# Index products spread in pairs among the projections, their sums placed between search rounds, and one tile searched for its smallest scores

### Which function is being tuned?

```python
proj = jnp.einsum('bsd,de->bse', h, w_in[i])
a_q, a_k, a_v, i_q, i_k, i_w, b_q, b_k, b_v = jnp.split(proj, SPLIT_POINTS, axis=-1)
...
rel = jax.nn.relu(jnp.einsum('bthd,bsd->bths', qib, k_idx))
score = jnp.einsum('bth,bths->bts', wb, rel)
score = jnp.where(admissible[None], score, -jnp.inf)
_, sel = lax.top_k(score, n_keep)          # n_keep = 256
...
logits = jnp.einsum('bthd,btkhd->bhtk', qb, k_sel) * attn_scale
prob = jax.nn.softmax(logits, axis=-1)
```

### What was edited?

The four pairs of tile 2 stay together at the head of the list. From tile 3 on, each pair is an entry of its own, with 0 to 4 projection tiles ahead of it (`SPREAD`). 33 projections stand ahead of the last pair and 15 behind it, where 38 and 10 stood ahead of and behind the last tile's products. On VectorE the sums of tile t+1 no longer follow the whole search of tile t: the pair's two sums are placed inside it, behind 1/5, 2/5, 3/5 and 4/5 of its rounds. Tile 2 has 384 keys, so that keeping 256 is dropping 128: its weights are negated, and 16 rounds mark the 128 largest negated scores, on a view in reversed order of columns; inadmissible keys are filled with +3e38 instead of -3e38, and the last comparison is turned round.

```diff
+DROPS = [2]
...
-        BETWEEN = (4, 6, 8, 9, 11)
+        def n_rounds(t):
+            return (P * (t + 1) - NKEEP if t in DROPS else NKEEP) // 8
+
+        def rounds_ahead(t, pair):
+
+            return n_rounds(t - 1) * (pair + 1) // 5
+
+        SPREAD = {3: (0, 2, 0, 1), 4: (0, 2, 1, 2), 5: (1, 3, 1, 2), 6: (1, 4, 1, 2), 7: (2, 4, 2, 2)}
+        mixed = [("index", 2, pair) for pair in range(4)]
         rest = [(g, t) for g in range(2, NGR) for t in range(NT)]
-        mixed = []
-        for t in range(2, NT):
-            mixed.append(("index", t, None))
-            m = BETWEEN[t - 2] if t < NT - 1 else len(rest)
-            mixed += [("project", g, t_) for g, t_ in rest[:m]]
-            rest = rest[m:]
-        assert not rest and sum(BETWEEN) <= 5 * NT
+        for t in range(3, NT):
+            for pair in range(4):
+                m = SPREAD[t][pair]
+                mixed += [("project", g, t_) for g, t_ in rest[:m]]
+                rest = rest[m:]
+                mixed.append(("index", t, pair))
+        mixed += [("project", g, t_) for g, t_ in rest]
...
-                    for u in range(8 * (a - 2), 8 * (a - 1)):
+                    for u in (8 * (a - 2) + 2 * t, 8 * (a - 2) + 2 * t + 1):
                         act.wait_ge(l_rdy, u + 1)
                         if u >= 2:
                             act.wait_ge(rel_used, u - 1)
...
-                    for pair in range(4):
-                        u = 8 * (a - 2) + 2 * pair
-                        if u:
-                            pe.wait_ge(l_act, u)
-                        for c in range(0, n, 512):
...
+                    u = 8 * (a - 2) + 2 * t
+                    if u:
+                        pe.wait_ge(l_act, u)
+                    for c in range(0, n, 512):
+                        e = min(c + 512, n)
+                        for j in range(2):
+                            r = slice(HD * j, HD * j + HD)
+                            m = pe.matmul(lg[j][:, c:e], qiT[r, t, a * P:(a + 1) * P], kiT[r, c:e], start=True, stop=True)
...
-                        dve.tensor_scalar(iws[:, t, :], raw[r % 2][:, HD:HD + 8], WSCALE, None, ALU.mult).then_inc(iw_rdy, 1)
+                        dve.tensor_scalar(iws[:, t, :], raw[r % 2][:, HD:HD + 8], -WSCALE if t in DROPS else WSCALE, None, ALU.mult).then_inc(iw_rdy, 1)
...
-                for h in range(8):
+            def weigh_pair(t, pair):
                 n = P * (t + 1)
+                for h in (2 * pair, 2 * pair + 1):
                     u = 8 * (t - 2) + h
                     dve.wait_ge(l_act, u + 1)
...
+            for pair in range(4):
+                weigh_pair(2, pair)
+            for t in range(2, NT):
+                n = P * (t + 1)
                 dve.wait_ge(rel_used, 8 * (t - 1))
-                link(dve.memset(score[t][0:CH, n - CH:n], FILL))
-                for _ in range(NKEEP // 8):
-                    link(dve.max(m8, score[t]))
-                    link(dve.match_replace(score[t], m8, score[t], TAKEN))
-                link(dve.tensor_scalar(score[t], score[t], 0.5 * (FILL + TAKEN), MASK, ALU.is_gt, ALU.mult))
+                link(dve.memset(score[t][0:CH, n - CH:n], -FILL if t in DROPS else FILL))
+                order_of = score[t][:, ::-1] if t in DROPS else score[t]
+                for i in range(n_rounds(t)):
+                    link(dve.max(m8, order_of))
+                    link(dve.match_replace(order_of, m8, order_of, TAKEN))
+                    for pair in range(4):
+                        if t + 1 < NT and i + 1 == rounds_ahead(t + 1, pair):
+                            weigh_pair(t + 1, pair)
+                link(dve.tensor_scalar(score[t], score[t], 0.5 * (FILL + TAKEN), MASK, ALU.is_lt if t in DROPS else ALU.is_gt, ALU.mult))
```

More of the change, by code:

```diff
@@ L1007, in _ @@
                     n = P * (a + 1)
-                    for pair in range(4):
-                        u = 8 * (a - 2) + 2 * pair
-                        if u:
-                            pe.wait_ge(l_act, u)
-                        for c in range(0, n, 512):
[L1013 to L1018, removed]
+                    u = 8 * (a - 2) + 2 * t
[6 more added lines that the diff above has]
+                            m = pe.matmul(lg[j][:, c:e], qiT[r, t, a * P:(a + 1) * P], kiT[r, c:e], start=True, stop=True)
+                            if e == n:
+                                m.then_inc(l_rdy, 1)
                 else:
@@ L1394, in _ @@
             dve.wait_ge(iw_rdy, NT)
-            for t in range(NT):
+            for t in range(2):
+                link(dve.memset(score[t], 0.0))
+                link(dve.memset(score[t][0:CH, P * (t + 1) - CH:P * (t + 1)], MASK))
+            def weigh_pair(t, pair):
                 n = P * (t + 1)
[L1397 to L1400, removed]
-                for h in range(8):
+                for h in (2 * pair, 2 * pair + 1):
                     u = 8 * (t - 2) + h
```

### Where does the old version spend its time?

How to read it: one execution, slowest core, us unless ns; L and a number is a source line. 1 busy time by engine, 2 the same in 40 slices (tenths; PEclk the granted TensorE clock), 3 DMA queues, 4 the chain that set the end, 5 groups by cost and what they waited for, 6 DMA issues and landing times.

```text
span 2341.9 us, 30877 instructions
## 1 busy us (share of the span) xinstructions
PE 2108.9 (90%) x9070; PEld 1451.0 (62%) x9071; DVE 1619.3 (69%) x2606; ACT 931.7 (40%) x1441; POOL 396.7 (17%) x421
## 2 busy tenths in 40 slices
PE   7978998896889999978899999999999999994997
PEld 4533444344666777744477778888888777783443
DVE  7588999796444555524667786767666777877995
ACT  2211112212233444411157675666555666661111
POOL 0000144341000000000011111111111111113662
PEclk9988999996788999988889999999999999997999
DMA  4201110004222222054269897878776998978772
GB/s 179 99 0 36 36 36 14 23 0 175 90 90 90 91 90 91 8 189 155 90 221 353 311 340 261 313 276 293 293 256 237 326 346 290 344 266 313 262 272 86
DMA packets 92382, 423.92 MB, mean 181 GB/s; under 512 B 17424, under 2 KB 18576, under 8 KB 66832
## 3 DMA queue, kind: packets, MB, share of 16 engines
q1 hardware_dynamic: 53856, 301.24, 35.3%
q0 software_dynamic: 23472, 67.14, 8.9%
q10 hardware_dynamic: 14976, 54.53, 5.7%
HBM read 374.10 MB, written 100.66 MB: 203 GB/s over the span
## 4 chain that ended last, share of the span: by engine, by line
PE 66%; DVE 20%; DMA 6%; issue 4%; ACT 3%; POOL 1%; POOLq 0%; SPq 0%; ACTq 0%; DVEq 0%
PE logit L1214 20%; PE logit L1226 10%; PE acc L985 9%; DVE at L1416 5%; PE logit L1162 5%; DVE at L1415 5%; PE turn L961 4%; PE acc L1064 4%; PE turn L1111 3%; DVE acc L1766 3%; PE logit L1041 3%; PE logit L1080 2%; DMA raw_up<-in_w_exp_up 2%; DMA y_slots<-at 2%; PE logit L1016 1%
## 5 line engine op out<-in xcount | busy, mean ns | idle before, releaser
L985 PE MATMUL acc<-at,at 128*128 128x512 f32 (+1 forms) x1024 | 411.8, 558 | 0.0
L1572 DVE TENSOR_TENSOR lo_up<-raw_up,hi_up 128x1024 fp32r<-128x1024 f32 x256 | 296.5, 1220 | 103.3 <-ACT hi_up L804 103.3
L985 PEld LDWEIGHTS acc<-at,at 128*128 128x128 f32 x1024 | 184.1, 192 | 203.3 <-issue 203.3
L804 ACT ACTIVATE hi_up<-raw_up 128x1024 fp32r<-128x1024 f32 x256 | 249.9, 1048 | 54.4 <-DMA raw_up<-in_w_exp_up 27.4
L755 ACT ACTIVATE at<-turn 128x512 f32<-128x512 f32 (+4 forms) x232 | 122.3, 534 | 282.7 <-PE turn L961 263.1
L1214 PE MATMUL logit<-hi_up,xT_hi 128*128 128x512 f32 x768 | 204.4, 409 | 25.2 <-issue 24.3
L1214 PE MATMUL logit<-hi_up,xT_lo 128*128 128x512 f32 x768 | 195.3, 396 | 0.0
L1214 PE MATMUL logit<-lo_up,xT_hi 128*128 128x512 f32 x768 | 191.0, 391 | 0.0
L961 PE MATMUL turn<-at,at 128*128 128x128 f32 x792 | 137.4, 301 | 56.5 <-DVE at L1323 17.5
L679 POOL COPY at<-idx_all 128x1 uint32 (+1 forms) x99 | 46.2, 467 | 832.4 <-PE turn L1111 721.2
L785 ACT ACTIVATE at<-acc 128x512 f32<-128x512 f32 x64 | 35.3, 551 | 355.8 <-PE acc L985 355.8
(11 more groups left out here) (223 smaller groups left out, 3414.4 us busy)
## 6 DMA issues: line engine op xcount, KB each, us to landing
raw_up<-in_w_exp_gate SPq DMA_DIRECT2D x64, 1024.0 KB, 8.8
raw_up<-in_w_exp_up SPq DMA_DIRECT2D x64, 1024.0 KB, 10.9
raw_dn<-in_w_exp_down SPq DMA_DIRECT2D x64, 1024.0 KB, 7.9
y_slots<-at ACTq DMA_DIRECT2D x104, 512.0 KB
at<-in_w_in SPq DMA_DIRECT2D x7, 2048.0 KB, 7.8
at<-in_x SPq DMA_DIRECT2D x8, 512.0 KB, 8.0
h_emb<-at SPq DMA_DIRECT2D x8, 512.0 KB, 2.6
at<-in_w_o SPq DMA_DIRECT2D x1, 4096.0 KB, 12.9
```

Source lines behind the costliest of these rows:

```text
L804: act.activation(hi[:, h], raw_w[:, h], ACT.Copy).then_inc(hi_rdy, 1)
L985: m = pe.matmul(pa[u % 2][:, 0:n], hT[:, k, t * P:(t + 1) * P], w_sl[g % 2][:, k, 0:n], start=(k == 0), stop=(k == KC - 1))
L1572: dve.tensor_tensor(lo[:, h], raw_w[:, h], hi[:, h], ALU.subtract).then_inc(done, 1)
```

### How fast was the old version?

| | us |
|---|---|
| time, median of 3 runs | 2341.77 (2339.07 to 2343.95) |
| profiled execution, its own time | 2343.56 |
| its span | 2341.9 |
| TensorE matmul busy (PE) | 2108.9 (90%) |
| VectorE busy (DVE) | 1619.3 (69%) |
| ScalarE busy (ACT) | 931.7 (40%) |
| GpSimd busy (POOL) | 396.7 (17%) |
| L1415 MAX8, 192 of them | 171.9 |
| L1416 MATCH_REPLACE8, 192 of them | 168.2 |
| share of the chain of waits at L1415 and L1416 | 5% and 5% |

### Faster or slower?

New time over old: 0.9828, so faster.

The changed kernel took 2301.93 us (median of 4 runs, 2300.75 to 2304.71) against 2342.86 us for the kernel before in the same session (2339.07 to 2345.77): ratio 0.9828, 95% interval 0.9810 to 0.9846, 40.9 us less. The times in the experiments are compared with 2342.55 us, the median of 12 runs of the kernel before.

The account below looks back on a forecast made before the run. The prediction took the stage of projections and index search to end with VectorE, TensorE close to it. 20 us of rounds plus 11 us of waits made 31 us, search end near 521 us: 2311 us, range 2302 to 2325.

Parts of the forecast that it names:

- Both engines end close together, and a gain counts only if both get shorter.: Projection and index search stage: TensorE's first logits at 545.29 us, VectorE's last round at 550.6; both must get shorter.
- 16 rounds less are worth 20 us.: VectorE's search of the 384-column tile: half its rounds go, at 1.25 us each, so 16 are worth 20 us.
- Of 20.9 us of waiting ahead of the sums, 5 and 4 stay, 11 go.: VectorE's waits for ScalarE's relu: of 20.9 us, some 5 stay in the first tile, about 4 in the second, 11 go.
- TensorE's last pair near 392 us, projections done near 503, logits near 510.: TensorE's queue: last pair near 392 us, 15 projections behind it end near 503, logits near 510, 10 us ahead of VectorE.
- The strongest way to the other side: ScalarE blocked at relus starves TensorE 2 us at each of 20 pairs; stage 8 us later, 2350 us; slower: 0.02.
- Everything behind attention's start should shift whole.: From attention's start on: all later work should move by the stage's whole gain, forecast at 31 us.

### Why was the prediction right in direction and too small in size?

The forecast was 31 us less (2311 us); 40.9 us came. The main cause: the stage of projections and index search, which ends when both TensorE has its projections and VectorE its last search, became 36.2 us shorter (attention's first reduction at 517.7 instead of 553.9 us). VectorE was busy 22.0 us less, 19.3 of them the 16 search rounds, and idle 14.2 us less; TensorE kept pace because its waits for relus fell from 45.0 to 8.3 us. Neither half of the change does it alone: with only the fewer rounds the kernel took 2334.23 us (8.3 less), with only the pairs and sums spread 2315.38 us (27.2 less), with both 2301.93 us (40.9 less).

**"Both engines end close together, and a gain counts only if both get shorter."** Right. With 16 rounds left out of the old kernel's last tile, which takes 41 us from VectorE alone (half of that tile's kept keys are left out), attention began only 3.0 us sooner: VectorE stood 34.0 us waiting for TensorE's logits. The two ends were 8.7 us apart in the profile before (545.3 and 553.9), and that was the most that VectorE alone could bring.

**"16 rounds less are worth 20 us."** Right as work, wrong as a gain by itself. MAX8 fell from 171.9 to 162.8 us, MATCH_REPLACE8 from 168.2 to 159.5 us, with 1.5 us of value loads besides (16 at 92 ns): 19.3 us of busy time. In the old order only 6.9 us of it reached the end of the stage, because VectorE's waits ahead of its sums grew by 11.3 us, 8.7 of them in one wait for products that stood behind four projections; in the new order 13.0 us did. With the second pair's products placed directly behind the first pair's, the stage ended at 510.7 us, 20.0 us before the spread kernel with all its rounds (530.7); that order was not run with all the rounds, and 2.4 us of the difference can be that kernel's own wait there.

**"Of 20.9 us of waiting ahead of the sums, 5 and 4 stay, 11 go."** This term was mis-sized, twice and in opposite ways. Waiting was 26.1 us, not 20.9: the other 5.2 us stood on another source line, the first sum of a tile, and the prediction left them out. And 12.4 us stayed, not 9: 2.6 in the first tile (5 forecast) and 9.8 in the second (4 forecast). The first tile had no 5 us to keep: its sums waited 2.8 us in the kernel before. 13.7 us went. Two rows of the kernel before show the parts that were passed over (the waits of the first sums; the sums over 384 columns, with their idle time last):

```profile
DVE at L1407 <- ACT at L837: 5.2, 1, 5.2
```

```profile
L1409 DVE SCALAR_TENSOR_TENSOR at<-at,at,at 128x384 f32<-128x384 f32 x7 | 4.3, 618 | 3.2 <-ACT at L837 2.8
```

The profile puts the 9.8 us down to "issue", that is, to nothing it can name; the timeline of the changed kernel (VectorE, then ScalarE, then TensorE) says what it was.

```profile
122.97 0.56 DVE L1428 MAX8 at<-at 128x8 f32<-128x384 f32 x1
134.03 1.61 DVE L1417 SCALAR_TENSOR_TENSOR at<-at,at,at 128x512 f32<-128x512 f32 x2 [9.85 <-issue]
```

```profile
132.30 0.60 ACT L794 ACTIVATE at<-acc 128x512 f32<-128x512 f32 x1 [6.27 <-PE acc L994]
133.35 1.08 ACT L846 ACTIVATE at<-logit 128x512 f32<-128x512 f32 x2 [0.46 <-PE logit L1024]
```

```profile
116.30 15.96 PE L994 MATMUL acc<-at,at 128*128 128x512 f32 x32
132.19 1.13 PE L1024 MATMUL logit<-at,at 64*128 64x512 f32 x4
```

TensorE is in two projections from 116.3 to 132.2 us, makes the pair's products, ScalarE applies the relu, and VectorE's sum starts when the first relu is there. VectorE had reached that point at 124.2 us: six rounds of the short tile take 7.5 us, two projections 16. With the second pair's products placed ahead of both projections there was no wait ahead of its sums, 0.6 and 2.9 us ahead of the two pairs behind it, and the kernel took 2296.54 us.

**"TensorE's last pair near 392 us, projections done near 503, logits near 510."** Right: the last pair's products were made from 389.8 to 391.8 us, the last projection ended near 501, logits came at 507.3. The queue could be walked through with one duration for a projection and one for each relu and sum, because almost nothing waited: in the stretch from 151 to 205 us of the changed kernel TensorE was busy for all 54.0 us (the third figure).

```profile
151.00:205.00 54.00, 54.00 (x145) 23.71 (x144) 51.34 (x104) 10.00 (x15) 0.00 (x0) 1.00 0.11 39
```

**"The strongest way to the other side: ScalarE blocks at a relu until VectorE's next sum and starves TensorE at every pair, and the reversed view is slower."** ScalarE did block, and much (its relu at L846, until VectorE's sums at L1417 and L1415):

```profile
ACT at L846 <- DVE at L1417: 76.5, 25, 10.3
ACT at L846 <- DVE at L1415: 15.2, 3, 6.3
```

That is 91.7 us in 28 waits, for VectorE to use a relu buffer. TensorE waited only 8.3 us for relus at its products. The kernel gives it two banks for projections, so it goes on with the next one while ScalarE stands, and the longest such wait (10.3 us) is shorter than two projections (7.3 us each); that the banks are the reason is read from the code, no run took one away. The Trainium skill ("PSUM — Partial Sum Buffer", "Engine vs sequencer instructions") calls the queues of ScalarE, VectorE and GpSimd strictly first in, first out; the trace agrees for ScalarE: after it had stood for 8.35 us, it applied both relus from 231.91 us on, and only then, at 233.74 us, copied out a projection, without any wait for it. The reversed view cost nothing: a MAX8 over 384 columns took 560 ns on average in it and 562 ns in plain order.

**"Everything behind attention's start should shift whole."** Not shown either way. The profiled span fell by 42.9 us and the median by 40.9, the stage by 36.2. In the trace of the changed kernel attention (first reduction to last logits) took 434.5 us instead of 437.6, and the experts (first to last product) 945.5 instead of 950.4. But with the fewer rounds alone the two were 436.2 and 947.6, with the spreading alone 434.7 and 949.5, with the pair placed sooner 436.6 and 947.7, without any order by how far they shifted. Each of these kernels won more time than its stage lost: 8.3 against 6.9 us, 27.2 against 23.2, 40.9 against 36.2, 46.0 against 43.2. So some 5 us of the 40.9 lie outside the stage, in code that the change does not touch, and what causes them, chance between profiled executions or something systematic, stays open.

In sum, 20 us of rounds and 11 us of waits, 31 us, stood against 22.0 and 14.2 us in the stage and about 5 us outside it. Of the 22.0 us of busy time 19.3 are the rounds; 1.9 are two instructions that GpSimd held up in the kernel before (told below).

### What carries over to other kernels?

When two engines run side by side and meet at a barrier, find both ends in the trace before pricing a cut on one of them: the gap between them is the most that it can bring alone. If a consumer's inputs are placed between other work, compare the producer's unit of work (here 7.3 us a projection) with the consumer's (here 1.25 us a round) tile by tile; the shortest tile is where the next inputs come late. And collect the waits of a stage from the list of all waits of the engine, not line by line, since the first and the later sums had different lines.

### What did the runs show of the hardware?

TensorE's clock followed its waits. Before, TensorE waited 12.30 us for one relu between 143 and 157 us, and the clock in 130 to 160 us was 0.76, between its two levels of 1.2 and 2.4 GHz; the four products of a pair took 1.13 us before that wait and 2.08 us behind it. The changed kernel, with waits of at most 1.5 us at the products, had 1.00 in the same stretch. The kernel before, then the changed one (granted clock in the third column from the end):

```profile
130.00:160.00 30.00, 15.56 (x39) 5.83 (x37) 26.50 (x65) 4.41 (x8) 0.00 (x0) 0.76 0.00 0
```

```profile
130.00:160.00 30.00, 27.66 (x74) 11.26 (x72) 24.48 (x54) 6.35 (x11) 0.00 (x0) 1.00 0.00 1
```

So taking waits from TensorE gave its work back some time too: over the whole stage it was busy 4.4 us less with the same work, at a mean granted clock of 0.97 instead of 0.93. The Trainium skill ("TensorE: Matmul & The Clock Gate", "HAM oscillation — how this bites in real kernels") describes the same thing for waits on loads: they bring the clock down again, and the work behind them starts slow; here the wait was for another engine.

VectorE and GpSimd got in each other's way. In the changed kernel two sums over 1024 columns that alone take 1.28 us each took 3.49 us together while GpSimd computed rotary embeddings, and GpSimd's two instructions took 2.06 and 2.25 us instead of 1.27:

```profile
413.82 3.49 DVE L1417 SCALAR_TENSOR_TENSOR at<-at,at,at 128x1024 f32<-128x1024 f32 x2
414.17 2.06 POOL L653 TENSOR_TENSOR at<-at,at 128x512 f32<-128x512 f32 x1 [3.46 <-ACT at L794]
416.18 2.25 POOL L654 TENSOR_TENSOR at<-at,at 128x512 f32<-128x512 f32 x1
```

The Trainium skill ("SBUF — State Buffer", "Who interferes with whom") says that VectorE and GpSimd share one pair of ports under an exclusive lock, so that one waits for the other; the trace agrees, with 0.9 us lost by VectorE here. The kernel before had lost about as much twice: a TENSOR_SCALAR over 1024 columns took 1.58 us (0.75 in the changed kernel) and one over 768 columns 1.59 us (0.56), each beside a GpSimd addition of 1.26 us. That is 1.9 of the 22.0 us of busy time that went. MAX8 and MATCH_REPLACE8 show no such thing: GpSimd was busy for 11.2 of the 20 us from 480 to 500 us, while the 1024 columns were searched, and the longest of all took 1.23 and 1.21 us, the same as their means over 1024 columns.
